# State updates of a two-way mLSTM scan by halves, and a new order for its last two tiles

**Profile.** The page is one execution under the profiler, slowest core; times in us unless marked ns, Lnnn a source line. Parts: engine busy times, 40 slices in busy tenths (PEclk is TensorE's granted clock), DMA queues, the critical chain, the costliest instruction groups (busy, mean ns, idle before and its releaser), DMA issues.

```text
span 827.2 us, 16295 instructions; the slowest of 8 cores (813.2 to 827.2 us)
## 1 busy us (share of the span) xinstructions
PE 697.2 (84%) x5260; PEld 434.5 (53%) x5260; DVE 404.8 (49%) x841; ACT 386.3 (47%) x680; POOL 300.6 (36%) x353
## 2 busy tenths in 40 slices
PE   3679888898979878798778569999999999999666
PEld 1246444555545545455447346666665666666532
DVE  2461223322244676756735644555454656565444
ACT  4342645577565747557444234434344333444321
POOL 2440433334344325435144043333333333333243
PEclk9996999999999999999989899999999999999979
DMA  8930767386794893677957964777666656666501
GB/s 186 153 92 12 153 155 153 66 146 126 105 202 134 167 225 102 170 164 113 214 143 152 175 139 82 160 135 160 132 150 138 108 146 122 141 128 139 122 27 76
DMA packets 91970, 111.93 MB, mean 135 GB/s; under 512 B 46624, under 2 KB 64928, under 8 KB 90864
## 3 DMA queue, kind: packets, MB, share of 16 engines
q1 hardware_dynamic: 81760, 98.04, 50.3%
q0 software_dynamic: 10128, 12.86, 13.7%
HBM read 78.73 MB, written 34.88 MB: 137 GB/s over the span
## 4 chain that ended last, share of the span: by engine, by line
PE 63%; issue 10%; DVE 8%; DMA 6%; ACT 6%; POOL 4%; SPq 1%; DVEq 1%; ACTq 0%; POOLq 0%
PE ps_mm L1603 13%; PE ps_mm L1394 12%; PE ps_mm L1560 8%; PE ps_mm L1410 7%; PE ps_mm L1548 6%; PE ps_bb L1500 3%; PE ps_pd L1512 2%; ACT sb_hn L1098 2%; DVE sb_cs L1267 2%; DMA SR_s<-sb_sr 2%; DMA sb_xt<-xl 2%; DMA sb_c<-C_s 2%; PE ps_bb L1497 2%; POOL sb_vaf L841 1%; PE ps_mm L1591 1%
## 5 line engine op out<-in xcount | busy, mean ns | idle before, releaser
L1394 PE MATMUL ps_mm<-sb_ut,sb_w_mx 128*128 128x512 bf16 (+1 forms) x512 | 127.9, 400 | 5.5 <-DMA sb_ut<-sb_xn 2.9
L1267 DVE SCALAR_TENSOR_TENSOR sb_cs<-sb_cs,sb_gd,ps_pd 128x514 f32<-128x514 f32 x112 | 83.9, 749 | 26.4 <-PE ps_pd L1512 21.7
L1045 ACT ACTIVATE sb_cb<-sb_cs,sb_gd 128x514 bf16<-128x514 f32 x120 | 85.3, 717 | 15.6 <-DVE sb_cs L1267 14.6
L1410 PE MATMUL ps_mm<-sb_mxt,sb_cd 128*128 128x512 bf16 x320 | 83.5, 396 | 9.1 <-DVE sb_sr L1238 5.8
L1394 PEld LDWEIGHTS ps_mm<-sb_ut,sb_w_mx 128*128 128x128 bf16 x512 | 50.8, 102 | 63.8 <-issue 17.5
L903 POOL TENSOR_TENSOR sb_tt<-sb_tt,sb_c 128x1024 f32<-128x1024 f32 x15 | 31.9, 2125 | 138.4 <-DVE sb_tt L1307 138.4
L991 ACT ACTIVATE sb_mxt<-ps_mm 128x512 bf16<-128x512 f32 (+1 forms) x64 | 37.8, 595 | 88.0 <-PE ps_mm L1394 87.9
L1064 ACT ACTIVATE sb_px<-ps_mm 128x512 bf16<-128x512 f32 x34 | 20.3, 597 | 108.4 <-PE ps_mm L1548 108.4
L1135 DVE SCALAR_TENSOR_TENSOR sb_xn<-sb_xt,sb_ssr,sb_g_in 128x1024 bf16<-128x1024 f32 x32 | 47.8, 1492 | 46.3 <-POOL sb_ssr L798 41.1
L1002 ACT ACTIVATE sb_ctb<-ps_mm,sb_sm 128x512 bf16<-128x512 f32 x64 | 44.1, 692 | 46.4 <-PE ps_mm L1410 46.1
L1548 PE MATMUL ps_mm<-sb_w_px,sb_utp 128*128 128x512 bf16 x240 | 59.2, 392 | 4.5 <-DVE sb_sr L1238 4.5
(11 more groups left out here) (167 smaller groups left out, 1331.2 us busy)
## 6 DMA issues: line engine op xcount, KB each, us to landing
sb_xt<-xl SPq DMA_DIRECT2D x32, 512.0 KB, 5.3
sb_oo<-xl SPq DMA_DIRECT2D x16, 512.0 KB, 10.4
out<-sb_oo SPq DMA_DIRECT2D x16, 512.0 KB, 3.2
HF_s<-sb_hf SPq DMA_DIRECT2D x14, 512.0 KB, 7.9
sb_hf<-HF_s SPq DMA_DIRECT2D x14, 512.0 KB, 9.2
VAR_s<-sb_var SPq DMA_DIRECT2D x16, 257.0 KB, 4.8
UT_s<-sb_ut SPq DMA_DIRECT2D x8, 512.0 KB, 5.8
C_s<-sb_ctb SPq DMA_DIRECT2D x4, 1024.0 KB, 10.5
```

The costliest lines, as they stand in the source:

```text
L1045: e.activation(out=k.CB[T % 2][h][:, :, :], in_=k.CS[h][:, :, :], func=AF.Copy, scale=k.GD[:, T - 16, 4 * d + h:4 * d + h + 1]).then_inc(s ...
L1267: op = e.scalar_tensor_tensor(out=k.CS[h][:, :, :], in0=k.CS[h][:, :, :], scalar=scale, in1=k.PD[:, :, 0:257], op0=ALU.mult, op1=ALU.add)
L1394: op = e.matmul(ps[:, 0:n], lhsT=k.WMX[:, kc, cc * 128:(cc + 1) * 128], rhs=k.UT[b % 2][:, kc, 2:2 + n], start=(kc == 0), stop=(kc == 7))
L1410: op = e.matmul(ps[:], lhsT=k.CD[:, cc * 5 + j, :], rhs=k.MXT[b % 2][:, cc, j:j + 512], start=(j == 0), stop=(j == 4))
```

**Old kernel.**

| what | before |
|---|---|
| time, median of 3 runs | 825.48 us (824.87 to 828.02) |
| the profiled execution's own time | 828.28 us |
| its span, slowest of 8 cores (all: 813.2 to 827.2) | 827.2 us |
| TensorE matmuls busy | 697.2 us (84%) |
| VectorE, ScalarE, GpSimd busy | 404.8, 386.3, 300.6 us |
| TensorE busy from 700 to 760 us, granted clock | 56.83 of 60 us, 1.00 |
| TensorE busy from 780 to 790 us, granted clock | 1.99 of 10 us, 0.70 |
| TensorE busy from 790 to 800 us, granted clock | 8.65 of 10 us, 0.79 |
| TensorE busy from 800 to 810 us, granted clock | 6.77 of 10 us, 0.83 |
| TensorE busy from 810 to 827 us, granted clock | 9.67 of 17 us, 0.94 |
| a state update on VectorE (`X`, x112) | 749 ns |

**Task.**

```python
def step(carry, xs):                       # one chunk of 128 tokens, one direction
    ...
    num = jnp.einsum('bhts,bhse->bhte', s, vj) + inter_w[..., None] * jnp.einsum('bhtd,bhde->bhte', qj, C)
    den = jnp.sum(s, axis=-1) + inter_w * jnp.einsum('bhtd,bhd->bht', qj, n)
    h = num / jnp.maximum(jnp.abs(den), jnp.exp(-m_t))[..., None]
    ...
    C_new = decay[..., None, None] * C + jnp.einsum('bhs,bhsd,bhse->bhde', ws, kj, vj)
    n_new = decay[..., None] * n + jnp.einsum('bhs,bhsd->bhd', ws, kj)
...
    h = h_fwd + h_bwd
    mu = jnp.mean(h, axis=-1, keepdims=True)
    var = jnp.mean(jnp.square(h - mu), axis=-1, keepdims=True)
    h = (h - mu) * lax.rsqrt(var + EPS)
...
    y = jnp.concatenate([y_pool, y_m], axis=-1)
    h = h + jnp.einsum('bse,ed->bsd', y, w_out[l])
return rms_norm(h, norm_out_g)
```

**Modification.** A state update's two matmuls signal on their own (`Ua` for the first bank, `U` for the second), VectorE scales and adds each 257 columns in an instruction of its own (`Xa`, `X`), and the next update's first matmul waits for `Xa` alone. From tile 17 of the backward scan on, the steps come in an order written out by places in time (`last_tiles`). For tile 16, the last, squaring, final scaling and store go by halves of 512 columns, and one more GpSimd instruction adds the two half sums. The diff, without the bookkeeping of the semaphores' counts:

```diff
@@ -254,13 +254,34 @@
 
 
 def fa_list(T):
-    return [(2.5, [("bn", T)]), (2.0, [("rs", T)]), (0.5, [("nm", T)]), (2.5, [("hn", T)]), (0.5, [("sct", T)]),
+    return [(2.5, [("bn", T)]), (2.0, [("rs", T)]), (0.5, [("nm", T)]), (2.5, [("hn", T)]), (2.8, [("sct", T)]),
             (1.5, [("hT", T), ("ymt", T)]), (5.0, [("ym", T)])]
 
 
 def fb_list(T):
     return [(3.5, [("wo", T, 0), ("oo", T, 0)]), (4.5, [("wo", T, 1), ("oo", T, 1)]), (1.5, [("osq", T)]), (1.0, [("os", T)]),
             (1.0, [("outt", T), ("outst", T)])]
+
+
+def last_tiles(bulk):
+
+    pieces = [s for _, e in bulk for s in e]
+    assert sorted(pieces) == sorted([("px", 15, i) for i in range(2)] + [(n, 8, j) for n in ("pz", "band") for j in range(4)]), pieces
+    placed = [(0.0, [("ldx", 17), ("ldh", 16), ("ldct", 16)])]
+    for T, at in ((17, (0.1, 1.2, 2.8, 4.6, 5.8, 7.2, 8.4)), (16, (9.2, 10.0, 10.3, 11.8, 12.6, 13.0, 14.0))):
+        placed += [(t, e) for t, (_, e) in zip(at, scan_list(1, T))]
+    for T, at in ((18, (0.0, 0.2, 2.6, 2.7, 3.0, 6.3, 8.6)), (17, (9.0, 10.9, 13.4, 13.5, 14.0, 16.0, 18.2)),
+                  (16, (14.6, 16.8, 18.4, 18.5, 19.0, 21.5, 24.5))):
+        placed += [(t, e) for t, (_, e) in zip(at, fa_list(T))]
+    for T, at in ((19, (2.0, 7.0, 10.5, 12.2, 14.0)), (18, (19.5, 23.0, 27.0, 27.2, 29.0)), (17, (26.8, 30.4, 34.2, 34.4, 36.5))):
+        placed += [(t, e) for t, (_, e) in zip(at, fb_list(T))]
+    placed += [(14.1, [("ldx", 16)])]
+    placed += [(t, [("px", 15, i)]) for i, t in enumerate((0.3, 5.0))]
+    placed += [(t, [("pz", 8, j)]) for j, t in enumerate((10.3, 12.0, 14.2, 16.5))]
+    placed += [(t, [("band", 8, j)]) for j, t in enumerate((13.6, 16.0, 18.3, 18.8))]
+    placed += [(34.0, [("wo", 16, 0), ("oo", 16, 0)]), (37.0, [("osqh", 0), ("osh",)]), (37.5, [("wo", 16, 1), ("oo", 16, 1), ("osqh", 1), ("os", 16)])]
+    placed += [(40.0, [("outth", 0), ("outsth", 0), ("outth", 1), ("outsth", 1)])]
+    return [s for _, e in sorted(placed, key=lambda p: p[0]) for s in e]
 
 
 def fold_lists(b):
...
@@ -291,9 +312,10 @@
     share = sum(w for w, _ in bulk) / 14
     steps = paced(steps, (("px", 8), ("pz", 8), ("mz", 8), ("out", len(WO_ROWS))))
     steps += [("ldx", 30), ("ldx", 29)]
-    for T in range(31, 15, -1):
-        if T >= 17:
-            steps += [("ldc", T - 1), ("ldqv", T - 1)]
+    for T in range(31, 16, -1):
+        steps += [("ldc", T - 1), ("ldqv", T - 1)]
+        if T == 17:
+            return steps + last_tiles(bulk)
         if T == 30:
             steps += [("ldx", 31)]
         if 16 <= T <= 28:
...
@@ -311,8 +333,6 @@
             part.append(bulk.pop(0))
             w += part[-1][0]
         steps += merged(scan_list(1, T) + ([(6.0, [])] if T <= 17 else []), fa_list(T + 1) if T < 31 else [], fb_list(T + 2) if 16 < T < 30 else [], part)
-    steps += merged(fa_list(16) + [(3.0, [])], fb_list(18) + fb_list(17)) + [s for _, e in fb_list(16) for s in e]
-    return steps
 
 
 
...
@@ -394,6 +416,14 @@
     if u >= depth:
         engine, drain = pe.plan.freed[ring][u - depth]
         pe.after(engine, *drain)
+
+
+def pd_free(pe, st, dc):
+
+    u = pe.plan.use[st]
+    if u >= 1:
+        engine, drain = pe.plan.freed["pd"][u - 1]
+        pe.after(engine, *(("Xa",) + drain[1:] if drain[0] == "X" and dc == 0 else drain))
 
 
 def mm(lane, k, *st):
...
@@ -708,6 +738,11 @@
             else:
                 sp.wait_ge(f"outst{T % 3}", 16 * ldx_nth(T + 3))
             e.dma_start(out=k.OO[T % 3][:], in_=k.xl[T * 128:(T + 1) * 128, :]).then_inc(s[f"ldx{T % 3}"], 16)
+        elif kind == "outsth":
+            half = a[0]
+            cols = slice(half * 512, (half + 1) * 512)
+            sp.after("dve", "outth", half)
+            e.dma_start(out=k.out[0:128, cols], in_=k.OO[1][:, cols]).then_inc(s["outst1"], 16)
         elif kind == "outst":
             T = a[0]
             sp.after("dve", "outt", T)
...
@@ -909,6 +944,19 @@
                 pool.after("pe", "B", 0, 31, 1)
                 pool.wait_ge("qst1", 32)
             e.tensor_tensor(out=k.YM[T % 2][:, :, :], in0=k.TT[:, :, :], in1=k.SMZ[p % 2][:, :, t:t + 128], op=ALU.mult).then_inc(s["pool_ym"], 1)
+        elif kind == "osh":
+            pool.after("act", "osqh", 0)
+            e.tensor_scalar(out=k.SS[:, 6:7], in0=k.SS[:, 4:5], scalar1=1.0 / D, scalar2=EPS,
+                            op0=ALU.mult, op1=ALU.add).then_inc(s["pool_osh"], 1)
+        elif kind == "os" and a[0] == 16:
+            pool.after("act", "osqh", 1)
+            pool.after("dve", "outt", 17)
+            e.tensor_scalar(out=k.SS[:, 7:8], in0=k.SS[:, 5:6], scalar1=1.0 / D, scalar2=None, op0=ALU.mult).then_inc(s["pool_os1"], 1)
+            pool.after("pool", "osh")
+            pool.wait_ge("pool_os1", 16)
+            e.tensor_tensor(out=k.SS[:, 1:2], in0=k.SS[:, 6:7], in1=k.SS[:, 7:8], op=ALU.add).then_inc(s["pool_os1"], 1)
+            pool.wait_ge("pool_os1", 17)
+            e.tensor_tensor(out=k.SS[:, 2:3], in0=k.SS[:, 1:2], in1=k.MH[:, 0:1], op=ALU.pow).then_inc(s["pool_os"], 1)
         elif kind == "os":
             T = a[0]
             n = 31 - T
...
@@ -1098,6 +1146,12 @@
                 op = e.activation(out=k.HN[:, h * 256:(h + 1) * 256], in_=k.HF3[(31 - T) % 3][:, h * 256:(h + 1) * 256], func=AF.Identity,
                                   scale=k.RS[:, 4 + h:5 + h], bias=k.RS[:, 8 + h:9 + h])
             op.then_inc(s["act_hn"], 1)
+        elif kind == "osqh":
+            half = a[0]
+            cols = slice(half * 512, (half + 1) * 512)
+            act.after("dve", "oo", 16, half)
+            act.after("act", "osq", 17)
+            e.activation(out=k.JUNK[:, cols], in_=k.OO[1][:, cols], func=AF.Square, accum_out=k.SS[:, 4 + half:5 + half]).then_inc(s["act_osqh"], 1)
         elif kind == "osq":
             T = a[0]
             act.after("dve", "oo", T, 1)
...
@@ -1251,10 +1305,11 @@
             e.reciprocal(out=k.DN[:, 4 + 2 * j:6 + 2 * j], in_=k.DN[:, 2 * j:2 * j + 2]).then_inc(s["dve_dn"], 1)
         elif kind == "X":
             d, T, h = a
-            dve.after("pe", "U", d, T, h)
             if d == 1 and T == 31:
                 dve.after("act", "cb", 0, 30, h)
-                op = e.tensor_copy(out=k.CS[h][:, :, :], in_=k.PD[:, :, 0:257])
+                for dc in range(2):
+                    dve.after("pe", "U" if dc else "Ua", d, T, h)
+                    e.tensor_copy(out=k.CS[h][:, dc, :], in_=k.PD[:, dc, 0:257]).then_inc(s["dve_X" if dc else "dve_Xa"], 1)
             else:
                 before = T - 1 if d == 0 else T + 1
                 dve.after("act", "cb", d, before, h)
...
@@ -1264,9 +1319,10 @@
                 else:
                     dve.after("dve", "X", d, before, h)
                     scale = k.GD[:, before - 16, 4 * d + h:4 * d + h + 1]
-                op = e.scalar_tensor_tensor(out=k.CS[h][:, :, :], in0=k.CS[h][:, :, :], scalar=scale, in1=k.PD[:, :, 0:257],
-                                            op0=ALU.mult, op1=ALU.add)
-            op.then_inc(s["dve_X"], 1)
+                for dc in range(2):
+                    dve.after("pe", "U" if dc else "Ua", d, T, h)
+                    e.scalar_tensor_tensor(out=k.CS[h][:, dc, :], in0=k.CS[h][:, dc, :], scalar=scale, in1=k.PD[:, dc, 0:257],
+                                           op0=ALU.mult, op1=ALU.add).then_inc(s["dve_X" if dc else "dve_Xa"], 1)
         elif kind == "ho":
             T, h = a
             HF = k.HF3[(31 - T) % 3]
...
@@ -1325,6 +1381,14 @@
             dve.after("pe", "wo", T, half)
             dve.wait_ge(f"ldx{T % 3}", 16 * ldx_nth(T))
             e.tensor_tensor(out=k.OO[T % 3][:, cols], in0=mm(dve, k, "wo", T, half)[:], in1=k.OO[T % 3][:, cols], op=ALU.add).then_inc(s["dve_oo"], 1)
+        elif kind == "outth":
+            half = a[0]
+            cols = slice(half * 512, (half + 1) * 512)
+            dve.after("pool", "os", 16)
+            dve.after("dve", "oo", 16, half)
+            dve.after("act", "osqh", half)
+            e.scalar_tensor_tensor(out=k.OO[1][:, cols], in0=k.OO[1][:, cols], scalar=k.SS[:, 2:3], in1=k.G_OUT[:, cols],
+                                   op0=ALU.mult, op1=ALU.mult).then_inc(s["dve_outth"], 1)
         elif kind == "outt":
             T = a[0]
             dve.after("pool", "os", T)
...
@@ -1501,7 +1565,6 @@
             op.then_inc(s["pe_B"], 1)
         elif kind == "U":
             d, T, h = a
-            bank_free(pe, "pd", 1, st)
             if d == 0:
                 pe.wait_ge("pool_va", T + 1)
                 pe.after(*(("act", "cTa", T) if T % 2 else ("dve", "cTd", T)))
...
@@ -1509,8 +1572,9 @@
             else:
                 _, va, ct, _ = qv_of(pe, k, T)
             for dc in range(2):
-                op = e.matmul(k.PD[:, dc, 0:257], lhsT=ct[:, h * 256 + dc * 128:h * 256 + (dc + 1) * 128], rhs=va[:, h, :], start=True, stop=True)
-            op.then_inc(s["pe_U"], 1)
+                pd_free(pe, st, dc)
```

(6 more changed lines are left out.)

**After the run.** Change in run time: -0.79%.

The changed kernel takes 820.53 us (median of 8 runs, 818.13 to 825.72) against 827.65 us for the kernel before in the same comparison (8 runs). The ratio of the times is 0.9921, with a 95% interval of 0.9899 to 0.9944: about 6.5 us faster, less than half of the 14 us forecast. The profiled execution took 818.13 us, with a span of 816.7 us on core 6, the slowest.

The account below looks back on a forecast made before the run. TensorE was taken to pace the backward scan, with its last 45 us a chain over four engines. 825.5 - 11 (tail) - 1 (end) - 4 (updates) = 809.5 us, plus 2 for GpSimd waits: 811.5 us, range 804 to 819.

Parts of the forecast that it names:

- tail minus 11 us: Last 45 us of the backward scan: most of 10.9 us of TensorE waits and some 4 us of slow matmuls come back.
- end minus 1: After the last matmul: square and scaling by halves take about 1.2 us off the path, one more GpSimd operation returns 0.3.
- updates minus 4: State updates by halves: about 0.12 us added to each, but 0.2 us net from each of 21 TensorE waits, 19.3 us in all.
- two back: 2 us added to the sum for waits that move to GpSimd, whose work on three tiles is closer together.
- one late load: Tail: load of the forward result, needed by the last eviction, still comes behind the same transfers and costs 2 to 3 us.
- the 0.3 us allowed: End: one more small GpSimd operation gives back 0.3 us of the about 1.2 us that halves take off the path.

**Why the prediction was wrong.**

The main cause of the 6.5 us is the written-out order of the last two tiles. Alone (with the last norm by halves, which was not tried apart; the stretch that it can shorten, from the last matmul to the end, gave 0.2 to 0.5 us), with whole state updates and one GpSimd multiplication at its old place, it gave a ratio of 0.9887 (0.9860 to 0.9913). The state updates by halves alone gave 1.0030 (0.9983 to 1.0076), the later place of that multiplication alone 1.0008 (0.9967 to 1.0048): these two parts add nothing that can be measured.

The direction and the place were right; the prediction's sum (tail minus 11 us, end minus 1, updates minus 4, two back) was too large in each of its gains. The tail is the stretch from tile 17's first scores in the backward scan to the last matmul; stage times are means of the 8 cores.

- *The tail, forecast minus 11 us, gave minus 6.6* (63.5 to 56.9 us). The prediction took back most of two waits of TensorE, 7.67 us for the eviction of the last tile's first heads and 3.23 us for its normalisation, and some 4 us of matmuls at the lower clock, and charged against them one late load, 2 to 3 us. The two waits did shrink, to 1.53 and 0.55 us, and the load cost nothing: the last tile's first eviction followed its own reciprocal by 0.17 us. The step that failed is that nothing else would come in their place. TensorE's idle time in the tail fell by 5.4 us only (15.0 to 9.6 us), and of the slow matmuls 1.2 us came back (busy for 48.5 and 47.3 us), because new waits came, above all from VectorE's queue: with one of the two pooling projections moved behind tile 17's second state update, TensorE came to that update while VectorE still stood at a final scaling and at tile 18's statistics. It waited 2.04 and 2.61 us there (and 1.72 us ahead of the last tile's first scores), and after the 2.61 us eight matmuls took 3.62 us instead of 1.89 us, at a granted clock of 0.50. With those statistics put behind the update the two waits fell to 0.27 and 1.22 us and that slow projection was gone. But the tail shortened by 2.1 us only, since the now later heads made a wait of 1.77 us and the last scores waited 0.8 us longer. So this queue is shown as the cause of those waits, and of a part of the missing gain.
- *A part of the diff was not priced.* One weight in a list, 0.5 to 2.8, puts transposing and gating later in every tile; the prediction put it at nothing, without a reason. In the kernel before it takes 2.7 us from the backward scan, hardly more than the 2.4 us by which equal programs differ there, and gives 4 us to the tail (63.5 to 67.6 us; on none of the 8 cores under 67.0). Beside the new order it pushes the gating of tile 19 further into the tail (it ends 2.7 us after the tail's start instead of 1.1 us): with whole updates the tail is 57.1 us with it and 54.9 us without. So some 2 us of the tail's missing 4.4 us go with it, in part the same time as above, since the wait of 2.04 us is 0.74 us without it; the new order with updates by halves and the old weight was not run. The times of these two kernels do not differ beyond their intervals (0.9901 and 0.9887).
- *The updates by halves, forecast minus 4 us, gave nothing.* Their price was right: 0.12 us of VectorE each (97.5 against 83.9 us for 112). So was the waits' shrinking: with the halves alone TensorE's waits for the update fell from 18.2 to 13.0 us (means of the 8 cores), a quarter of a microsecond for each of some 20. The step that failed is that what goes from a wait goes from the time. The interval of the kernel's ratio, 0.9983 to 1.0076, leaves at most 1.4 us of gain; what took the rest is not shown. Nor is the larger fall in the full change (18.2 to 8.6 us) the halves' alone: the later multiplication by itself brings these waits to 13.3 us, and other waits come with it, for the gated result and for an output tile's eviction, 6.5 us together in the changed kernel.
- *The end, forecast minus 1 us, gave minus 0.2* (7.6 to 7.4 us from last matmul to the end). The squaring fell from 1.16 to 0.73 us, but GpSimd's part grew from 0.89 to 1.31 us (start of its first to end of its last instruction), more than the 0.3 us allowed. The scaling did not shrink on the path: its first half began 0.58 us after GpSimd's last instruction, where the whole one had begun after 0.23 us, and both halves took 1.41 us on VectorE where one instruction took 1.28 us; the halves only let the store begin on the first.
- *The allowance of 2 us for waits moved to GpSimd* was too small, and named the wrong engine for the largest: TensorE's new waits in the tail are for VectorE. VectorE had itself waited 4.33 us for GpSimd ahead of that final scaling, but what share of the new waits this makes is not shown.

The stage means of the two profiled executions add up to more than the timed difference (tail 6.6, scans 2.8, end 0.2 us); the time goes by the slowest of 8 cores, and the scans' part is little more than equal programs differ by.

**What to carry to other kernels.**

When steps are reordered to fill a wait of one engine, follow each other engine's own queue at the place the filler was taken from: what stood there covered something too. Read a list of weights as a change to every tile, and price it. And a wait that many small instructions share is not a sum of gains: here some 20 waits shrank by a quarter of a microsecond each and the time stayed where it was, so try such a part alone before counting on it.

**What the runs showed of the hardware.**

*A tiny VectorE instruction waits for GpSimd.* In the kernel before, on its slowest core, the 128x4 product of means and scales takes 0.15 us in 15 of its 16 places, and 1.38 us in the one where GpSimd is multiplying 128x1024 values. In the changed kernel it takes 1.47 us from 760.70 us, while GpSimd multiplies 128x1024 bf16 values from 760.26 to 762.16 us, and ends 0.02 us behind it. With tile 18's statistics later it took 1.78 us, from 759.88 us, beside the same GpSimd instruction to 761.63 us. The place of the GpSimd multiplication decides it: put later in every tile, by one number in the kernel before, it makes the product take 0.40 and 1.25 to 1.54 us by turns in its third to thirteenth place; with the new order of the last tiles alone it stays at 0.15 us in all of these. In the kernel before, a final scaling of 1.28 us took 2.70 us beside the same GpSimd instruction. An eviction from PSUM, 0.68 us from 760.10 us, ran through it without delay. The instructions that are held read two operands from SBUF. The Trainium skill, page "SBUF — State Buffer", section "SBUF: two separate sides", states that the pair of ports is an exclusive lock and "the other fully blocks". The product's rows agree; the scaling ended 1.08 us behind GpSimd's instruction, 0.2 us sooner than a full wait would have it. In the changed kernel this is part of the 2.61 us wait, because the eviction of tile 17 stands behind that product.

*Cores start apart.* From 60 to 100 us, in code that the change does not touch, the granted clock was 0.68 on core 6 of the changed kernel, between its two levels of 1.2 and 2.4 GHz, and 1.00 on core 2, after TensorE had been busy alike (23.1 and 22.7 of 30 us) ahead of it; why the two differ is not shown. Their forward scans start at 264.5 and 253.4 us. That 11 us is more than the whole change gives, and it is why the stages were compared apart.
